# The overflow's branch of a mixture-of-experts trunk, moved two units later

### What is the reference?

```python
h2 = rms_norm(x, norm2_g[l])
g_top = argmax(h2 @ w_group + b_group)                 # one of 4 groups
elog  = (h2 @ w_expert + b_expert)[group g_top]        # 8 experts of it
top_p, top_e = top_k(softmax(elog), 2)                 # two of them
for each expert e, for its tokens xb:
    gt, up = split(xb @ w_gate_up[e], 2)               # 1024 -> 2 x 512
    y = (silu(gt) * up) @ w_down[e]                    # 512 -> 1024
x = x + sum over a token's two experts of weight * y
```

### Which lines change?

`BRANCH` goes from `UNITS - 3` to `UNITS - 1`, from 8 to 10. So TensorE's loop makes four passes in place of three, and ScalarE's and VectorE's loops eight in place of six; units 8 and 9 run in them, and their straight copies behind the branch are taken out, in both layers. On SyncE the loads of units 8 and 9 move ahead of the branch, in the order in which they were. The branch now stands between unit 9 and unit 10, the last, on all four engines. The code of the overflow, of the `Else` arms and of the units stays as it is.

```diff
-BRANCH = UNITS - 3
+BRANCH = UNITS - 1
...
             for u in range(4, BRANCH):
                 load_home(u, 0 if u % 2 else 9)
                 load_rest(u)
-            load_home(BRANCH, 9)
             sp.wait_ge(routed, at(routed, l, 1))
...
             sp.nop()
-            load_rest(BRANCH)
-            load_home(UNITS - 2, 0)
-            load_rest(UNITS - 2)
             last = l * EXPERTS + (UNITS - 2) * TRIO
...
             pe.nop()
-            unit(BRANCH, TRIO, trio_lanes(BRANCH - 1, away=True), turn=BRANCH // 2, away=True)
-            unit(BRANCH + 1, TRIO, trio_lanes(BRANCH), turn=BRANCH // 2)
             unit(UNITS - 1, TRIO, trio_lanes(UNITS - 2, away=True), last=True, turn=UNITS // 2, away=True)
...
             act.nop()
-            main_unit(BRANCH)
-            main_unit(BRANCH + 1)
             main_unit(UNITS - 1)
...
             ve.nop()
-            inner_unit(BRANCH)
-            inner_unit(BRANCH + 1)
             if l < DEPTH - 1:
```

### What does the profiler show before the change?

The page is one execution under the profiler, slowest core; times in us unless marked ns, Lnnn a source line. Parts: engine busy times, 40 slices in busy tenths (PEclk is TensorE's granted clock), DMA queues, the critical chain, the costliest instruction groups (busy, mean ns, idle before and its releaser), DMA issues.

```text
span 1315.1 us, 17981 instructions
## 1 busy us (share of the span) xinstructions
PE 1124.5 (86%) x7434; PEld 509.5 (39%) x7435; DVE 417.9 (32%) x859; ACT 199.6 (15%) x439; POOL 165.5 (13%) x186
## 2 busy tenths in 40 slices
PE   9999999999766696569899999999996766775697
PEld 6445546433321232123264455464332312331232
DVE  5799733311100111011185996232111101110111
ACT  4423404000000000000054224030000000000000
POOL 1767300000000000000044762000000000000000
PEclk9999999999978897789999999999998878987899
DMA  8533687999999999999974326979999999999997
GB/s 275 184 129 129 256 343 298 383 426 428 434 428 426 431 435 428 425 430 424 404 219 170 126 88 256 391 275 424 423 428 433 431 431 426 435 431 428 425 421 302
DMA packets 61985, 462.72 MB, mean 352 GB/s; under 512 B 20488, under 2 KB 20704, under 8 KB 40416
## 3 DMA queue, kind: packets, MB, share of 16 engines
q1 hardware_dynamic: 60880, 461.70, 85.0%
q10 hardware_dynamic: 1040, 0.09, 0.1%
HBM read 460.73 MB, written 1.05 MB: 351 GB/s over the span
## 4 chain that ended last, share of the span: by engine, by line
PE 66%; DMA 28%; SPq 3%; issue 1%; DVE 1%; ACT 1%; DVEq 0%
DMA pool_all<-in_w_gate_up_dram 26%; PE ps L1135 23%; PE ps L857 9%; PE ps L1151 4%; PE ps L891 4%; PE ps L731 4%; PE ps L916 3%; PE ps L1050 2%; PE ps L1082 2%; PE ps L710 2%; PE ps L741 2%; PE ps L872 2%; DMA pool_all<-in_w_down_dram 2%; SPq L538 2%; SPq L634 2%; PE ps L775 1%
## 5 line engine op out<-in xcount | busy, mean ns | idle before, releaser
L1135 PE MATMUL ps<-pool_all,xs 128*32 128x512 f32 (+1 forms) x2816 | 332.5, 631 | 158.6 <-DMA pool_all<-in_w_gate_up_dram 157.0
L1135 PEld LDWEIGHTS ps<-pool_all,xs 128*32 128x32 f32 x2816 | 91.7, 116 | 391.9 <-issue 389.7
L1151 PE MATMUL ps<-pool_all,early 128*32 128x512 f32 (+1 forms) x1408 | 160.3, 605 | 23.0 <-ACT early L1487 13.4
L1941 DVE SCALAR_TENSOR_TENSOR rope<-rope,ps 128x512 f32<-128x512 f32 x22 | 15.1, 687 | 505.7 <-ACT rope L1485 505.7
L857 PE MATMUL ps<-pool_all,hT 128*128 128x512 f32 x256 | 114.6, 598 | 0.0
L1485 ACT ACTIVATE rope<-ps 128x512 f32<-128x512 f32 x22 | 13.1, 597 | 626.6 <-PE ps L1135 626.6
L1151 PEld LDWEIGHTS ps<-pool_all,early 128*32 128x32 f32 x1408 | 44.9, 111 | 123.9 <-issue 121.2
L2230 POOL TENSOR_TENSOR pool_all<-pool_all 128x512 f32<-128x512 f32 x64 | 79.8, 1278 | 37.3 <-DVE pool_all L1717 37.3
L1082 PE MATMUL ps<-xs,cst 128*128 128x512 f32 x176 | 81.4, 605 | 0.0
L1050 PEld LDWEIGHTS ps<-cst,hT 128*128 128x128 f32 x640 | 73.0, 192 | 16.8 <-issue 16.8
L1050 PE MATMUL ps<-cst,hT 128*128 128x128 f32 x640 | 76.8, 278 | 0.0
(11 more groups left out here) (262 smaller groups left out, 1020.0 us busy)
## 6 DMA issues: line engine op xcount, KB each, us to landing
pool_all<-in_w_gate_up_dram SPq DMA_DIRECT2D x38, 4096.0 KB, 27.7
pool_all<-in_w_down_dram SPq DMA_DIRECT2D x58, 2048.0 KB, 21.8
pool_all<-in_w_gate_up_dram SPq DMA_DIRECT2D x34, 2048.0 KB, 15.6
pool_all<-in_w_in_dram SPq DMA_DIRECT2D x12, 2048.0 KB, 11.4
pool_all<-in_w_gate_up_dram SPq DMA_DIRECT2D x24, 1024.0 KB, 11.8
pool_all<-in_w_gate_up_dram SPq DMA_DIRECT2D x24, 512.0 KB, 12.7
pool_all<-in_w_glu_dram SPq DMA_DIRECT2D x4, 2048.0 KB, 10.8
pool_all<-in_w_out_dram SPq DMA_DIRECT2D x4, 2048.0 KB, 12.1
```

Source lines behind the costliest of these rows:

```text
L1135: mm = pe.matmul(ps[r, half], xT[:, k // 4, k % 4, r], lane_cols(n, h, k % 4, half), start=(k == 0), stop=(k == KC - 1), skip_group_check= ...
L1151: mm = pe.matmul(ps[r, 2 + half], ffT[:, c, r], lane_cols(n, 2, c, half), start=(c == 0), stop=(c == 3), skip_group_check=True)
```

### How fast was the old version?

| what | value |
| --- | --- |
| median of three runs | 1317.05 us (1316.51 to 1317.36) |
| profiled execution, its own time | 1316.96 us |
| span of that execution, first to last instruction | 1315.1 us |
| TensorE busy | 1124.5 us, 86% of the span |
| VectorE, ScalarE, GpSimd busy | 417.9, 199.6 and 165.5 us |
| moved by the DMA engines | 462.72 MB, 352 GB/s over the span |
| TensorE's mean granted clock | 0.934 of full speed |

### Did it help?

Run time stayed within half a per cent, up by 0.37%.

| | median of its runs | lowest to highest | ratio, 95% interval |
| --- | --- | --- | --- |
| before | 1316.92 us (8 runs) | 1316.44 to 1317.36 | |
| after | 1321.76 us (8 runs) | 1319.95 to 1323.72 | 1.0037 (1.0028 to 1.0047) |

The change costs 4.8 us. Lines from the branch on stand some lines higher than before (L1240 is L1236 now, L1135 is L1131, L1082 is L1078).

The account below looks back on a forecast made before the run. TensorE's lines and, in the expert stage, weight loads at 430 GB/s bound the kernel. Layer 1's lateness, 7.4 + 0.4 + 2.0 = 9.8 us less 3.1 covered, gave 1316.96 + 6.7 - 0.3 = 1323.4 us, range 1319.5 to 1329.6.

Parts of the forecast that it names:

- The dear jump moves with the branch: TensorE's jump over the overflow's code, moved behind unit 9, still takes about 6.8 us in layer 1, 0.3 in layer 2.
- the 0.64: Chance given to the case that only layer 1's jump is dear, 1321.4 to 1325.6 us, likeliest 1323.4.
- The sign that I went by: A 16 KB packet of code came during layer 2's loop passes, where the jump was cheap; none in layer 1's.
- The pause: TensorE's array stands still ahead of unit 10 in layer 1: 8.7 us of sequencer work less 1.3 spare, 7.4 us.
- The loop's 0.4 us: Unit 9 run in the loop, its wait values worked out from registers, costs TensorE 0.4 us more than straight code.
- The clock: Unit 10's first products behind layer 1's pause run at a low clock, costing 2.0 us, bounds 0 and 2.9.
- The cover in layer 1: Unit 10's three waits for weights in layer 1 swallow up to 3.1 us of TensorE's lateness.
- Layer 2: With a cheap jump TensorE is 1.35 us late at unit 10, under the cover of 3.58 us, so nothing is lost.
- the 0.95 of the sum: In layer 2 TensorE's array comes late to unit 10 by 2.25 less 1.3 us, 0.95 us.
- SyncE, VectorE, ScalarE, the shorter code: The three engines' moved branches cost nothing, SyncE's queue running dry had chance 0.04; less code fetched gains 0.3 us.
- The total: The whole kernel's forecast time, 1323.4 us, made against the profiled execution of 1316.96 us.

Follow-up runs that it names:

- e9: The kernel after with 21 products of 48 columns replacing two warm-up products at TensorE's start, and without the overflow's last gather on TensorE in both layers; 1323.40 us.
- e7: The kernel after with two warm-up products at TensorE's start replaced by twelve of 80 columns, which puts later code 40 instructions further on; 1324.58 us.
- e4: The kernel after with five extra products of 512 columns on TensorE ahead of the branch in layer 1; 1321.97 us.
- e6: The kernel before with six extra products of 512 columns on TensorE ahead of unit 10 in both layers, branch left behind unit 7; 1319.82 us.
- e1: The kernel after with TensorE's branch left behind unit 7 and its units 8 and 9 straight; 1316.78 us.
- e2: The kernel before with TensorE's branch alone moved behind unit 9 and its units 8 and 9 in the loop; 1323.56 us.
- e11: The kernel after with all its code, plus already met waits on TensorE ahead of the loop, 132 in layer 1 and 380 in layer 2; 1343.14 us.

### Why was the prediction right, step by step?

- **The dear jump moves with the branch.** Held: 6780 ns became 6257 in layer 1, 327 in layer 2. But the reason given for it, that an arm which is jumped over stays what it is, was too weak to carry the 0.64: the price hangs on where the code lies. The change takes code out only behind the branch, so layer 1's jump kept its place in the block, 15 instructions ahead of its end, and layer 2's came by luck to 51 where it had been 50.
- **The sign that I went by**, a packet of code during the passes where the jump was cheap, held nearly everywhere: each cheap jump to a next block had such a packet (e9's layer 2, too, at 1010.04, just ahead of the first pass's end). The exception is e7's layer 2, which had one at 1104.12 and a dear jump, whose target lies one block beyond the next.
- **The pause.** 8.7 - 1.3 = 7.4 us forecast, 7.04 measured; the jump was 0.5 shorter than its row.
- **The loop's 0.4 us.** ScalarE's wait shows on TensorE as 0.94 us ahead of unit 9's down products, where the straight code has 0.54. Unit 9's scatter was only 0.15 us later for it: most of it was covered.
- **The clock: mis-sized.** 2.0 us taken, 9.95 - 7.07 = 2.88 measured, the upper bound of 2.9; in e4, with the clock at 1.00, the same products took 2.66 less.
- **The cover in layer 1: mis-sized.** 3.1 us taken from the three waits that the timeline prints, 4.2 measured, both in after (0.15 + 7.11 + 2.88 late, less 5.90 at the end) and in e6. The rest of the wait stands inside merged groups: before, 56 down products took 6.86 us, where 64 take 7.07 without a wait, which is 6.19 for 56. That the two mis-sized terms nearly cancel is luck: 6.7 forecast for layer 1, 5.9 measured.
- **Layer 2: missing.** Nothing forecast, 0.98 measured; the three waits for weights are gone, not shorter by 1.35 in all. The first pause, 1.06 us, is the 0.95 of the sum. The second, 2.16 us, was not in it: the packet with the next block came at 1285.22, after the jump had landed near the end of its block. That and a slower clock behind it, 15.23 us for 122 products where 128 take 13.94, outran the cover.
- **SyncE, VectorE, ScalarE, the shorter code.** Nothing, by e1 and e2; what TensorE's own shorter code gives, of the 0.3 us forecast, no run shows by itself. The queue kept 419 GB/s between 600 and 640 of after, 418 before, so it did not run dry; this is the line of its transfers there:

```profile
DMA packets 2108, 16.75 MB, mean 419 GB/s; under 512 B 234, under 2 KB 234, under 8 KB 1002
```

- **The total.** 1323.4 us forecast for an execution like the profiled one, which took 1323.72; the median was 1321.76, so that the change cost 4.8 us where 6.4 was forecast. Executions spread over 3.8 us in after and 0.9 in before. That the wait for a fetch under a full queue and the clock behind it differ from run to run would fit, but no run shows it; it stays open. Open too is what decides between the two rows of the table, 27 and 50 instructions: whether the next block's packet needs that much time ahead of the jump back to the loop's start, or something else. That was not tried between 27 and 50.

### What carries over to other kernels?

A jump over unlikely code is free only in a place where the engine waits for something else anyway: leave it in the longest pause of the queue that sets the pace, or make the code under it short, before you fill that pause. When code moves or grows anywhere ahead of a jump, measure the jump again in each copy, since its price changes with its place and not with its work. And read the cover that a late engine has from a stretch's whole length, with and without waits, not from the waits which the timeline prints.

### What had not been expected of the hardware

- One and the same jump on TensorE, over the same code, took from 0.33 to 7.00 us, by nothing but the place of its code; 40 instructions more at the kernel's start turned layer 2's 0.33 into 5.97 us.
- A cheap jump can be followed by a second stall some instructions on, where the target lies near its block's end: 2.16 us in after, 2.29 in e11, 5.49 in e4.
- Short products were dear at the kernel's start: 42 of 48 columns took 9.19 us, 0.22 each, where four of 512 took 3.78. TensorE's loads of stationary operands filled that time, 4.00 of the 4.00 us from 2 to 6. In the expert stage 32 products of 128 columns took 3.84 us, 0.12 each; why the loads were slower at the start was not sought.
